# Norm sums of a decoder trunk: eight matmuls of squares, or additions and two matmuls

### Which function is being tuned?

```python
def rmsnorm(x, g):
    xf = x.astype(jnp.float32)
    y = xf * lax.rsqrt(jnp.mean(xf * xf, axis=-1, keepdims=True) + EPS)
    return y.astype(x.dtype) * g

for l in range(DEPTH):
    shift, scale, gate = jnp.split(c_act @ ada_w[l] + ada_b[l], 3, axis=-1)
    h = modulate(rmsnorm(x, norm_g[l]), shift, scale)
    if l < N_A:
        y = pool_mixer(h, a_w_in[l], a_w_group[l], a_scale[l], a_w_out[l])
    else:
        if l == N_A:
            kb, vb = shared_kv_blocks(x, c_act, kv_norm_g, kv_ada_w, kv_ada_b, w_kv)
        y = swa_sink_mixer(h, kb, vb, pos_bias, mask, b_w_in[j], b_sinks[j], b_w_out[j])
    x = x + gate[:, None, :] * y
return rmsnorm(x, final_g)
```

### Which lines change?

In all frames but the first of A (0, 0), the small one called halo, and the first of B, VectorE adds four squared chunks (two chunks to two, then one to one) and TensorE multiplies one sum per half: two matmuls instead of eight. In A the two halves move: the first from behind the z projection of the second group to behind that of the third, the second from there to behind the third output chunk, and Ln and Exp move from the fourth group to the end of the stage; VectorE's order of residuals (r) and scalings (s) changes with it. In B the squares are spread over more units, the norm sum of an item's output (F) moves from unit 0 to unit 2, h is made ahead of hkv, the K projection gets a wait of its own for hkv, the transposition of the last unit moves back by one z chunk, and for later items the load of xn is issued ahead of that of xq.

```diff
+def sq_at(i):
+    if i < 0:
+        return {7: (0, 1, 2, 3, 4, 5, 6, 7)}
+    if i + 1 < 8:
+        return {3: (0,), 4: (1, 2, 3), 5: (4,), 6: (5,), 7: (6, 7)}
+    return {1: (0,), 3: (1,), 4: (2,), 5: (3,), 6: (4,), 7: (5, 6, 7)}
...
             def k_group(i, T):
+                if i >= 0:
+                    pe.wait_ge(s_h, H[("kv1" if i == 1 else ("B", i), "kv", 7)])
...
             def norm_sum(key, f):
                 b = take(key)
-                for c in range(8):
-                    if c % 4 == 0:
-                        pe.wait_ge(s_sq, SQ[(f, c + 3)])
-                    i_ = pe.matmul(pb[:, b, :], lhsT=ones[:], rhs=(xsq if c < 4 else xsq2)[:, c % 4, :],
-                                   start=(c == 0), stop=(c == 7))
+                if f == ("B", 0):
...
+                else:
+                    for half in range(2):
+                        pe.wait_ge(s_pa, PA[(f, half, 1)])
+                        i_ = pe.matmul(pb[:, b, :], lhsT=ones[:], rhs=(xsq, xsq2)[half][:, 0, :],
+                                       start=(half == 0), stop=(half == 1))
                 i_.then_inc(s_mm, 1)
+
+            def stats_added(key, f, half, b, T):
+                pe.wait_ge(s_pa, PA[(f, half, 1)])
+                pe.matmul(pb[:, b, :T], lhsT=ones[:], rhs=xsq[:, 0, :T],
+                          start=(half == 0), stop=(half == 1)).then_inc(s_mm, 1)
...
-                    if gi == 1:
+                    if nx == ("halo",) and gi in (1, 2):
+                        if gi == 1:
+                            take(("st",) + nx)
+                        stats_half(None, "halo", gi - 1, 7, 128)
+                    if nx != ("halo",) and gi == 2:
                         take(("st",) + nx)
-                        stats_half(None, frame(nx), 0, 7, width(nx))
-                    if gi == 2:
-                        stats_half(None, frame(nx), 1, 7, width(nx))
+                        stats_added(None, frame(nx), 0, 7, width(nx))
...
                     out(c, 0, 16)
+                    if c == 2 and nx != ("halo",):
+                        stats_added(None, frame(nx), 1, 7, width(nx))
...
-                    if u == 0 and i - 1 >= 8:
+                    if u == 2 and i - 1 >= 8:
                         norm_sum(("st", "F", i - 1), ("F", i - 1))
...
-                        if i + 2 < NI:
-                            norm_sum(("st", i + 2), ("B", i + 2))
-                    if c == 1 and attn:
+                    if c == (0 if attn else 3) and i + 2 < NI:
+                        norm_sum(("st", i + 2), ("B", i + 2))
+                    if c == 2 and attn:
                         turn(i, 7)
...
-                    if gi == 3:
+                    if gi == 3 and nx == ("halo",):
                         norm(frame(nx), ("st",) + nx, 7, width(nx))
...
                 if nx != ("halo",):
+                    norm(frame(nx), ("st",) + nx, 7, width(nx))
...
-                    if u >= 4 and i + 2 < NI:
-                        if u == 4:
-                            act.wait_ge(s_nl, 16 * (i + 3))
-                        for c in range(2 * u - 8, 2 * u - 6):
+                    if i + 2 < NI:
+                        for c in sq_at(i).get(u, ()):
+                            if c == 0:
+                                act.wait_ge(s_nl, 16 * (i + 3))
                             squares_b(("B", i + 2), c, xn)
...
-                    if 1 < i + 2 < 8:
-                        shifted(("B", i + 2), "kv", c, hkv, 4, TB)
                     if i + 2 < NI:
                         shifted(("B", i + 2), "h", c, h, layer_of(i + 2), TB)
+                    if 1 < i + 2 < 8 and c < 7:
+                        shifted(("B", i + 2), "kv", c, hkv, 4, TB)
...
                     expo(i + 1, 0, 1)
+                if 1 < i + 2 < 8:
+                    shifted(("B", i + 2), "kv", 7, hkv, 4, TB)
...
+            def add_squares(f, half, sq, T):
+                dve.wait_ge(s_sq, SQ[(f, half * 4 + 3)])
+                dve.tensor_tensor(out=sq[:, 0:2, :T], in0=sq[:, 0:2, :T], in1=sq[:, 2:4, :T],
+                                  op=ALU.add).then_inc(s_pa, 1)
+                dve.wait_ge(s_pa, PA[(f, half, 0)])
+                dve.tensor_tensor(out=sq[:, 0, :T], in0=sq[:, 0, :T], in1=sq[:, 1, :T], op=ALU.add).then_inc(s_pa, 1)
...
+                    if gi == 2 and nx != ("halo",):
+                        add_squares(frame(nx), 0, xsq, width(nx))
...
+                    add_squares(frame(nx), 1, xsq, width(nx))
+                    order = ("r0", "r1", "r2", "s0", "s1", "r3", "s2", "s3", "r4", "s4", "s5", "r5", "s6", "s7", "r6", "r7")
...
+                        if u == 7 and i + 2 < NI:
+                            add_squares(("B", i + 2), 0, xsq, TB)
...
+                    if u == 0 and i - 1 >= 8:
+                        add_squares(("F", i - 1), 1, xsq2, TB)
+                    if u == 7 and i < 0:
+                        add_squares(("B", i + 2), 0, xsq, TB)
                 if attn:
                     gate(i, 6)
+                if i + 2 < NI:
+                    add_squares(("B", i + 2), 1, xsq2, TB)
+                if attn:
                     normalize(i, 7)
                     gate(i, 7)
...
+                if i >= 8:
+                    add_squares(("F", i), 0, xsq, TB)
```

More of the change, by code:

```diff
@@ L174, in build_nc @@
                 group(("z", l, t, g, j), "a")
-            if gi == 1:
+            if gi == (1 if nx == ("halo",) else 2):
                 group(("sta",) + nx, None)
-            if gi == 2:
+            if gi == 2 and nx == ("halo",):
                 group(("st",) + nx, (7,))
@@ L184, in build_nc @@
             group(("res", l, t, c), "a")
+            if c == 2 and nx != ("halo",):
+                group(("st",) + nx, (7,))
             if (l, t, c) == (0, 0, 4):
@@ L215, in build_nc @@
                     group(("o", i, 7), (4, 5))
-                if i + 2 < NI:
-                    group(("st", i + 2), (1,))
-            if c == 1 and attn:
+            if c == (0 if attn else 3) and i + 2 < NI:
+                group(("st", i + 2), (1,))
+            if c == 2 and attn:
                 group(("t", i, 7), (7,))
@@ L236, in build_nc @@
     SQ = tally((f, c) for f in SQ_F for c in range(8))
+    PA = tally((f, half, n) for f in SQ_F if f not in (("A", 0, 0), "halo", ("B", 0)) for half in range(2) for n in range(2))
     RS_F = list(A_FR) + ["halo", ("B", 0)]
@@ L254, in made @@
             return ("h",)
-        return ("kv", "h") if f[0] == "B" and f[1] < 8 else ("h",)
+        return ("h", "kv") if f[0] == "B" and f[1] < 8 else ("h",)
     H = tally((f, n, c) for f in N_F for c in range(8) for n in made(f))
@@ L368, in build_nc @@
         s_yf = sem("s_yf")
+        s_pa = sem("s_pa")
         s_pooli = sem("s_pooli")
@@ L499, in norm_sum @@
                 b = take(key)
-                for c in range(8):
-                    if c % 4 == 0:
-                        pe.wait_ge(s_sq, SQ[(f, c + 3)])
-                    i_ = pe.matmul(pb[:, b, :], lhsT=ones[:], rhs=(xsq if c < 4 else xsq2)[:, c % 4, :],
-                                   start=(c == 0), stop=(c == 7))
+                if f == ("B", 0):
+                    for c in range(8):
+                        if c % 4 == 0:
+                            pe.wait_ge(s_sq, SQ[(f, c + 3)])
+                        i_ = pe.matmul(pb[:, b, :], lhsT=ones[:], rhs=(xsq if c < 4 else xsq2)[:, c % 4, :],
+                                       start=(c == 0), stop=(c == 7))
+                else:
[3 more added lines that the diff above has]
+                                       start=(half == 0), stop=(half == 1))
                 i_.then_inc(s_mm, 1)
+            def stats_added(key, f, half, b, T):
+                pe.wait_ge(s_pa, PA[(f, half, 1)])
+                pe.matmul(pb[:, b, :T], lhsT=ones[:], rhs=xsq[:, 0, :T],
+                          start=(half == 0), stop=(half == 1)).then_inc(s_mm, 1)
             def fold_group(g):
@@ L783, in _ @@
                                            scale=vecs_sb[:, col:col + 1]).then_inc(s_u, 1)
-                    if gi in (1, 2):
-                        if gi == 2:
+                    half = {1: 0, 2 if nx == ("halo",) else 3: 1}.get(gi)
+                    if half is not None:
+                        if half == 1:
                             act.wait_ge(s_mm, MM[("sta",) + nx])
@@ L790, in _ @@
                             act.wait_ge(s_xl[(n + 1) % 2], 16 * ((n + 1) // 2 + 1))
-                        squares(frame(nx), gi - 1, hx if nx == ("halo",) else xA[(n + 1) % 2], width(nx))
-                    if gi == 3:
+                        squares(frame(nx), half, hx if nx == ("halo",) else xA[(n + 1) % 2], width(nx))
+                    if gi == 3 and nx == ("halo",):
                         norm(frame(nx), ("st",) + nx, 7, width(nx))
@@ L836, in _ @@
             for c in range(8):
+                shifted(("B", 0), "h", c, h, 2, TB)
```

(26 more changed lines are left out.)

### What did one profiled run look like?

How to read it: one execution, slowest core, us unless ns; L and a number is a source line. 1 busy time by engine, 2 the same in 40 slices (tenths; PEclk the granted TensorE clock), 3 DMA queues, 4 the chain that set the end, 5 groups by cost and what they waited for, 6 DMA issues and landing times.

```text
span 2537.0 us, 42413 instructions; the slowest of 8 cores (2531.4 to 2537.0 us)
## 1 busy us (share of the span) xinstructions
PE 2430.5 (96%) x14888; PEld 1189.5 (47%) x14888; DVE 1532.2 (60%) x2254; ACT 1354.8 (53%) x2034; POOL 42.3 (2%) x80
## 2 busy tenths in 40 slices
PE   3999999999999999999999998799999999999996
PEld 1444444444445444444444454344444444444443
DVE  0555665576666766567665762555555565666666
ACT  3544444443434533444343445677777677777764
POOL 1000000000000000000000000000000000000000
PEclk7999999999999999999999999899999999999997
DMA  9962433232417644334342367122233642223221
GB/s 178 172 141 52 96 87 90 63 80 79 94 61 149 129 84 88 71 58 80 79 95 48 76 128 185 67 100 100 101 105 123 179 127 102 100 101 127 113 94 67
DMA packets 48364, 258.08 MB, mean 102 GB/s; under 512 B 6432, under 2 KB 24864, under 8 KB 30752
## 3 DMA queue, kind: packets, MB, share of 16 engines
q1 hardware_dynamic: 37936, 181.43, 20.9%
q0 software_dynamic: 10224, 73.93, 19.2%
HBM read 256.79 MB, written 72.48 MB: 130 GB/s over the span
## 4 chain that ended last, share of the span: by engine, by line
PE 90%; ACT 4%; DMA 3%; issue 2%; DVE 1%; POOL 0%; DVEq 0%; ACTq 0%; SPq 0%; POOLq 0%
PE pb L547 18%; PE pb L553 18%; PE pb L581 17%; PE pb L673 9%; PE pb L699 8%; PE pb L652 7%; PE pb L612 2%; PE pb L625 2%; ACT pe L855 2%; PE pb L470 2%; DMA W<-ada 2%; PE pb L503 2%; PE pb L478 1%; PE pb L634 1%; DMA xn<-x 1%
## 5 line engine op out<-in xcount | busy, mean ns | idle before, releaser
L547 PE MATMUL pb<-h,W 128*128 128x476 bf16 (+1 forms) x2304 | 473.8, 364 | 9.3 <-ACT h L724 6.0
L553 PE MATMUL pb<-h,W 128*128 128x476 bf16 (+1 forms) x2304 | 471.5, 363 | 0.0
L581 PE MATMUL pb<-m,W 128*128 128x476 bf16 (+1 forms) x2304 | 465.6, 362 | 1.2 <-DVE m L1019 1.1
L782 ACT ACTIVATE v<-pb,vecs_sb 128x476 f32<-128x476 f32 (+1 forms) x256 | 167.6, 655 | 407.8 <-PE pb L547 407.8
L724 ACT ACTIVATE h<-tmp,mods,gs 128x476 bf16<-128x476 f32 (+2 forms) x272 | 212.3, 792 | 248.6 <-DVE tmp L943 248.4
L547 PEld LDWEIGHTS pb<-h,W 128*128 128x128 bf16 x2304 | 224.0, 98 | 241.7 <-issue 13.8
L581 PEld LDWEIGHTS pb<-m,W 128*128 128x128 bf16 x2304 | 223.0, 97 | 240.3 <-issue 2.8
L553 PEld LDWEIGHTS pb<-h,W 128*128 128x128 bf16 x2304 | 225.4, 98 | 234.3
L855 ACT ACTIVATE pe<-pb 128x1024 bf16<-128x1024 f32 x256 | 248.5, 1022 | 55.0 <-PE pb L612 52.5
L652 PE MATMUL pb<-h,W 128*128 128x512 bf16 x1024 | 247.3, 386 | 12.4 <-ACT q L871 12.1
L803 ACT ACTIVATE sz<-pb 128x476 bf16<-128x476 f32 (+1 forms) x288 | 158.0, 563 | 155.7 <-PE pb L553 151.8
(11 more groups left out here) (108 smaller groups left out, 2112.5 us busy)
## 6 DMA issues: line engine op xcount, KB each, us to landing
xn<-x SPq DMA_DIRECT2D x16, 2048.0 KB, 10.4
xq<-x SPq DMA_DIRECT2D x16, 2048.0 KB, 8.8
aux<-ada POOLq DMA_DIRECT2D x23, 1024.0 KB, 11.1
x<-xq SPq DMA_DIRECT2D x16, 1024.0 KB, 12.6
y<-xq SPq DMA_DIRECT2D x16, 1024.0 KB, 4.3
xA<-xT SPq DMA_DIRECT2D x8, 1904.0 KB, 9.3
x<-xA SPq DMA_DIRECT2D x16, 952.0 KB, 3.7
xA<-x SPq DMA_DIRECT2D x8, 1904.0 KB, 9.6
```

The costliest lines, as they stand in the source:

```text
L547: i_ = pe.matmul(pb[:, b, :T], lhsT=w[:, k * 512 + j * 128:k * 512 + (j + 1) * 128], rhs=h[:, k, :T], start=(k == 0), stop=(k == 7))
L553: i_ = pe.matmul(pb[:, b, :T], lhsT=w[:, 4096 + k * 512 + j * 128:4096 + k * 512 + (j + 1) * 128], rhs=h[:, k, :T], start=(k == 0), stop=( ...
L581: i_ = pe.matmul(pb[:, b, :T], lhsT=w[:, (kk % 8) * 1024 + c * 128:(kk % 8) * 1024 + (c + 1) * 128], rhs=m[:, kk, :T], start=(n == 0), sto ...
L782: act.activation(out=v[:, sl + j, 16:16 + T], in_=src[:, :T], func=AF.Identity, scale=vecs_sb[:, col:col + 1]).then_inc(s_u, 1)
```

### What were the times without the change?

| | |
|---|---|
| median of 3 runs | 2536.34 us (2535.51 to 2542.73) |
| the profiled execution | 2538.57 us, span of the slowest core 2537.0 us |
| TensorE busy (matmul) | 2430.5 us, 96% of the span |
| VectorE busy | 1532.2 us, 60% |
| ScalarE busy | 1354.8 us, 53% |
| share of TensorE in the chain that ended last | 90% |
| mean granted clock, by core | 0.983 to 0.985 |
| TensorE waited in B for ScalarE's exponentials / its query copies | 19.4 us in 21 waits / 12.1 us in 15 |

### Did it help?

Change in run time: +0.48%.

The changed kernel takes 2552.44 us (median of four executions, three of them 2548.16 to 2552.55) against 2537.20: 1.0048 of the time before, 95% interval 1.0032 to 1.0065. It is slower by half a per cent. The profiled execution took 2548.16 us, with a span of 2546.5 us on its slowest core.

The account below looks back on a forecast made before the run. The prediction took TensorE to bound the kernel, busy in 2430.5 of 2537.0 us. From 2536 us it took 21 for the pooling layers and 18 for the attention layers: 2497 us, range 2482 to 2514.

Parts of the forecast that it names:

- 51 us of matmuls leave TensorE: Norm sums: two matmuls replace eight in 17 pooling and 23 attention frames, taking 21 and 30 us off TensorE.
- The pooling layers keep nearly all of their 21 us: Pooling layers: VectorE's additions hide; Ln, Exp and eight scalings need about 12 of the 16 us until the next stage.
- The squares spread over the units, with h made ahead of hkv: Attention layers: this gives back perhaps 5 of the 31 us that TensorE waits for ScalarE's exponentials and query copies.
- TensorE waits 0.6 to 1.3 us an item: Attention norm sums: waits for additions behind the last squares, about 13 us over 15 items, a few more at F additions.
- Net 16 to 20 us are left in the attention layers: Attention layers: the gain left of 30 us of matmuls after waits for additions and some 5 us given back.
- The strongest way to slower: Additions ahead of VectorE's probabilities and gates cost 23 frames 3 us each, late scalings a microsecond per pooling stage; slower 0.03.

Follow-up runs that it names:

- the order mended: The changed kernel with the first spread square moved from unit 1 to unit 2 in items 7 to 13, all else kept: span 2519.4 us, ratio to before 0.9942.

### Why was the prediction wrong?

It forecast 2497 us, faster (21 us off in the pooling layers, 18 in the attention layers); the kernel took 2552, slower. **The main cause of the loss is one pair of instructions in the wrong order across two engines.** The change lists ScalarE's first square for a later item in attention unit 1, and the norm sum that has to be read out of the same buffer first in unit 2 of TensorE. In each of items 9 to 13 ScalarE stands 3.8 us at that square, everything behind it too, and TensorE 2.8 us. With that one square moved to unit 2 and all else kept, those items fell from 63.4 to 59.0 us and the kernel's span from 2546.5 to 2519.4 us, 0.9942 of the time before (interval 0.9919 to 0.9965). With the sum moved ahead of the square instead, they took 58.9 to 59.3 us. With the same wrong order put into the kernel before, in which VectorE adds no squares, items 9 to 13 rose from 57.8 us to 63.1 to 64.6 on core 4 and the span from 2537.0 to 2565.7.

- *51 us of matmuls leave TensorE.* Too high, but no error of kind: its busy time fell by 35.5 us in the changed kernel and by 44.3 us once the order was mended (2430.5 to 2386.2). The difference between these two is mostly the lower clock behind the stalls, below: 8.2 us of it lie in items 9 to 13, where the same number of matmuls ran. Most of the rest is size: the norm sums' own busy time fell by 47.4 us (82.6 to 35.2), since a matmul of a pair costs 0.36 us (16.7/46) where the forecast took off six at 0.21 to 0.22.
- *The pooling layers keep nearly all of their 21 us, since the additions hide.* Right: their last output matmul starts 17.4 us earlier on core 4, and the sums there waited 0.0 us.
- *The squares spread over the units, with h made ahead of hkv, give back some 5 of the 31 us that TensorE waits for exponentials and query copies.* **This is the step that failed.** It counts no wait of a moved square. The buffer that the square of unit 1 writes is free only after a sum that the same change moves back to unit 2; that cost (317.2 - 295.2) = 22.0 us in items 9 to 13, by the trace with the square one unit later. The waits for exponentials and query copies rose from 31.5 to 42.6 us; with the square one unit later they are 26.3, and the 5 us are there. In item 7 the same square waits for its data instead, a load that lands late, 3.43 us on core 4: another 4.3 us there. How long that wait is differs by core, and so item 7 took 55.5 to 61.5 us, against 55.2 before; with the sum moved ahead it still took up to 59.8, with the square one unit later at most 56.1.
- *TensorE waits 0.6 to 1.3 us an item for the additions behind the last squares, some 13 us and a few more.* Right in size: 0.6 us in item 3 and 1.1 in item 11 of the changed kernel, and 0.6 more at the latter's F sum; 15.0 us in all at these sums.
- *Net 16 to 20 us are left in the attention layers.* Wrong even with the order mended: from item 1 on that kernel is 6.5 us slower than before on core 4, and 4.2 to 7.0 on the eight (on core 4 its span is 17.6 us shorter, and 24.1 us were won before item 0's output projection). In item 11 TensorE is busy 1.9 us less (56.59 to 54.69) and waits 4.7 us instead of 1.2. Of the 4.7 us, 1.7 are at the two sums, for the additions and for a gate behind them, a wait that the kernel before does not have with the sum in the same place; 0.4 are for query copies. Another 1.0 is for a Silu of the z projection, which ScalarE begins only when the last gate is done (it stands 2.8 us for it instead of 1.1). This wait comes in each of items 1 to 14, 14 us in all, and the forecast has no term for it; the trace puts it down to the last unit's transposition, which the change lists one z chunk later, but no run moved that back. The last 1.6 us are for exponentials, instead of 0.4. This rise is not the additions' doing: moving the F sum to unit 2 in the kernel before brought the same 1.6 us and took items 9 to 13 from 57.8 to 59.0 us. The eight matmuls of that sum had stood where TensorE had to wait anyway, so taking them out of there gave less than their length.
- *The strongest way to slower: additions in units with no room (23 frames at 3 us) and late scalings (1 us a pooling stage), about 2550 us.* The time was near by luck. Its own terms give 2536 - 51 + 69 + 17 = 2571 us, and the mechanism was another: moving one square or one sum restored the items with all additions in place.

### What carries over to other kernels?

When an instruction is moved ahead in a queue, look up what its wait stands for, the buffer it overwrites and the data it reads, and where in the other engine's queue that is released after the change; "the engine has time there" is not enough. A wait in a full queue holds everything behind it, so a square of 0.6 us can stop exponentials and copies that another engine needs at once. And work taken off the bottleneck is worth its length only where the bottleneck was not about to wait anyway.

### What did the runs show of the hardware?

A short stall cost more than its length, by TensorE's clock, and not on every core. The lines below give a window, its length, the busy us of TensorE, its weight loads, VectorE, ScalarE and GpSimd with counts, the granted clock, the DMA share and GB/s. First item 11 of the changed kernel on core 4, and two stretches in it: 4 us with the stall, and 3 us behind it;

```profile
2222.82:2286.35 63.53, 56.21 (x389) 26.80 (x388) 41.32 (x80) 43.91 (x62) 0.00 (x0) 0.97 0.26 100
2249.70:2253.70 4.00, 1.37 (x11) 0.74 (x12) 2.35 (x6) 3.91 (x7) 0.00 (x0) 1.00 0.00 0
2254.00:2257.00 3.00, 3.00 (x23) 1.60 (x22) 1.42 (x3) 1.85 (x4) 0.00 (x0) 0.50 0.00 0
```

then item 11 of the kernel before with the wrong order put in, on core 4:

```profile
2240.77:2303.84 63.07, 58.15 (x401) 27.37 (x400) 37.52 (x72) 43.95 (x62) 0.00 (x0) 0.97 0.26 101
```

and the same item on core 7 of the same execution:

```profile
2238.31:2300.03 61.72, 56.80 (x401) 27.16 (x400) 37.34 (x72) 43.80 (x62) 0.00 (x0) 1.00 0.27 103
```

Both cores stand 2.8 us at the same transposition. On core 7 the clock stays at 1.00 and the item takes 61.7 us; on core 4 it falls and the same 401 matmuls are busy 1.35 us longer. In the changed kernel it is 1.52 us in item 11 (56.21 against 54.69 with the order mended), so of the 4.28 us that the order costs there (63.53 less 59.25), 2.77 are the wait and 1.5 the clock. TensorE was busy 1.37 of the 4 us ahead of the fall. In them the granted clock was 1.00 (2.4 GHz), and behind it 0.50 (1.2 GHz), with TensorE busy throughout. The Trainium skill, "TensorE: Matmul & The Clock Gate", section "What's actually happening", gives these two levels as the two states of the clock; the trace agrees in these stretches. Why a stall of the same length lowers the clock on one core and not on another was not tried. Elsewhere this trace shows a third value: in three stretches of the pooling layers, 16 us together, the granted clock was 0.81 on cores 4 to 7, here on core 4:

```profile
1519.30:1526.10 6.80, 6.80 (x31) 3.18 (x30) 4.17 (x7) 6.38 (x8) 0.00 (x0) 0.81 0.96 160
```

From the first output matmul to the last the pooling layers took 1390.0 to 1390.6 us on these cores, and 1387.7 to 1387.8 on cores 0 to 3, which had no such stretch.
